# First norm by tokens, paired low-rank products, and norm squares summed on GpSimd

**Trace summary.** One profiled execution on the slowest core, in us unless ns is written; L12 is line 12 of the kernel. 1 busy time (PEld: TensorE's weight loads), 2 busy tenths in 40 slices (PEclk: granted clock), 3 DMA queues, 4 the chain that ended last, 5 costly groups with the idle time before them and its releaser, 6 DMA issues.

```text
span 2143.2 us, 41531 instructions
## 1 busy us (share of the span) xinstructions
PE 1945.3 (91%) x17523; PEld 1697.5 (79%) x17523; DVE 1183.4 (55%) x2106; ACT 490.9 (23%) x752; POOL 547.9 (26%) x512
## 2 busy tenths in 40 slices
PE   5999999999889996989999997998497889999995
PEld 3677778888865676989999985774276879999994
DVE  4318334554453207858475626899705776648353
ACT  3203211111111013322222223210213332222222
POOL 0000000000000002454545420893001355545440
PEclk8999999999977698999999998999698999999998
DMA  5022100000003011222323231210211213232321
GB/s 142 11 69 69 50 1 14 14 13 8 9 21 76 20 46 40 69 85 78 94 77 90 64 82 44 65 37 0 60 55 34 59 49 109 66 93 71 97 59 52
DMA packets 228795, 117.56 MB, mean 55 GB/s; under 512 B 26322, under 2 KB 226474, under 8 KB 228618
## 3 DMA queue, kind: packets, MB, share of 16 engines
q1 hardware_dynamic: 228633, 115.21, 19.2%
HBM read 109.23 MB, written 6.67 MB: 54 GB/s over the span
## 4 chain that ended last, share of the span: by engine, by line
PE 67%; DVE 18%; issue 9%; ACT 3%; POOL 1%; DMA 1%; DVEq 1%; ACTq 0%; SPq 0%; POOLq 0%
PE ps L761 28%; PE ps L484 28%; PE ps L574 10%; DVE arena L1603 7%; POOL wsplit L1641 1%; DVE arena L1370 1%; DVE tmp L1197 1%; DVE arena L1527 1%; DVE arena L1531 1%; DVE arena L1372 1%; DVE arena L1536 1%; DVE arena L1510 1%; DMA arena<-ffn_w_in 1%; DVE arena L1376 1%; ACT wsplit L1072 0%
## 5 line engine op out<-in xcount | busy, mean ns | idle before, releaser
L1641 POOL TENSOR_TENSOR wsplit<-arena,wsplit 128x1024 fp32r<-128x1024 f32 x152 | 363.9, 2397 | 1166.2 <-ACT wsplit L1072 1165.9
L761 PE MATMUL ps<-hsplit,wsplit 128*128 128x288 f32 x4224 | 582.2, 300 | 16.6 <-POOL wsplit L1641 15.4
L761 PEld LDWEIGHTS ps<-hsplit,wsplit 128*128 128x128 f32 x4224 | 575.4, 192 | 21.7 <-POOL wsplit L1641 17.2
L484 PE MATMUL ps<-arena 128*128 128x288 f32 (+4 forms) x2048 | 525.7, 421 | 18.3 <-ACT arena L1162 6.5
L484 PEld LDWEIGHTS ps<-arena 128*128 128x128 f32 (+4 forms) x2048 | 397.4, 195 | 145.6 <-issue 24.2
L761 PE MATMUL ps<-hidsplit,wsplit 128*128 128x288 f32 x2112 | 291.0, 300 | 20.9 <-POOL wsplit L1641 20.9
L761 PEld LDWEIGHTS ps<-hidsplit,wsplit 128*128 128x128 f32 x2112 | 288.5, 193 | 22.6 <-issue 13.3
L574 PE MATMUL ps<-arena 64*64 64x64 f32 (+2 forms) x7200 | 260.9, 227 | 21.4 <-DVE arena L1370 12.9
L574 PEld LDWEIGHTS ps<-arena 64*64 64x64 f32 x7200 | 247.0, 141 | 34.7 <-DVE arena L1370 16.7
L1072 ACT ACTIVATE wsplit<-arena 128x1024 fp32r<-128x1024 f32 x152 | 155.6, 1053 | 198.1 <-PE ps L761 72.6
L1603 DVE SCALAR_TENSOR_TENSOR arena<-arena,par 128x512 f32<-128x512 f32 x322 | 175.9, 624 | 0.1
(11 more groups left out here) (176 smaller groups left out, 1518.5 us busy)
## 6 DMA issues: line engine op xcount, KB each, us to landing
arena<-ffn_w_in SPq DMA_DIRECT2D x88, 512.0 KB, 3.8
arena<-ffn_w_out SPq DMA_DIRECT2D x48, 384.0 KB, 3.4
arena<-conv_w_in SPq DMA_DIRECT2D x16, 512.0 KB, 3.9
arena<-rwkv_wk SPq DMA_DIRECT2D x8, 512.0 KB, 5.5
arena<-rwkv_wr SPq DMA_DIRECT2D x8, 512.0 KB, 3.8
arena<-rwkv_wv SPq DMA_DIRECT2D x8, 512.0 KB, 3.8
arena<-rwkv_wo SPq DMA_DIRECT2D x8, 512.0 KB, 4.7
arena<-ffn_w_out SPq DMA_DIRECT2D x16, 256.0 KB, 2.8
```

Source lines behind the costliest of these rows:

```text
L484: ins = pe.matmul(ps[0:m, o:o + HALF], lhs, rhs[:, HALF * z:HALF * z + HALF], start=st, stop=sp)
L761: ins = pe.matmul(ps[:, s + 512 * z:s + 512 * z + HALF], lhs(u, i), rhs[:, v, j, HALF * z:HALF * z + HALF], start=i == 0 and n == 0, stop= ...
L1641: p.tensor_tensor(wsplit[:, at % 4, 1], ring[:, at % 2], wsplit[:, at % 4, 0].bitcast(F32), ALU.subtract)\
```

**Old kernel.**

| what | before |
|---|---|
| median of 3 runs (range) | 2139.02 us (2136.78 to 2141.65) |
| the profiled execution: its time, its span | 2145.0 us, 2143.2 us |
| TensorE busy, share of the span | 1945.3 us, 91% |
| VectorE busy | 1183.4 us, 55% |
| GpSimd busy | 547.9 us, 26% |
| ScalarE busy | 490.9 us, 23% |
| chain that ended last: TensorE, VectorE, issue, ScalarE | 67%, 18%, 9%, 3% |

**Computes.**

```python
def _rmsnorm(x, g):
    y = x * lax.rsqrt(jnp.mean(x * x, axis=-1, keepdims=True) + NORM_EPS)
    return y * g
...
xx = xprev - x                       # x is the normed input, xprev the token before
xr, xw, xk, xv, xa, xg = (x + xx * mix[m] for m in range(6))
r, k, v = xr @ wr, xk @ wk, xv @ wv
w_log = -softplus(-(w0 + tanh(xw @ w1) @ w2)) - 0.5     # w1 1024x64, w2 64x1024
a = sigmoid(a0 + (xa @ a1) @ a2)                        # a1 1024x64, a2 64x1024
g = sigmoid(xg @ g1) @ g2                               # g1 1024x160
...
def _conv_ffn(x, buf, w_in, dw_w, dw_b, w_out):
    h, new_buf = _causal_dwconv(x @ w_in, buf, dw_w, dw_b)
    g, u = jnp.split(h, 2, axis=-1)
    return (silu(g) * u) @ w_out, new_buf
...
for i in range(2):                   # the trunk: norms n0..n3 of layer 0, n4..n7 of layer 1
    x = x + _rmsnorm(mixer(_rmsnorm(x, gain[i, 0])), gain[i, 1])
    x = x + _rmsnorm(ffn(_rmsnorm(x, gain[i, 2])), gain[i, 3])
```

**Patch.** The first norm works on x as it lies in memory, tokens on partitions: VectorE squares and sums each row, ScalarE scales the rows by their own factor, TensorE transposes them a second time, and VectorE multiplies by the gain on the way out of PSUM. The parameter loads are shared between two queues. The k projection comes first, four tiles together, channel tile by channel tile as the mixes arrive; the products with w1 and a1 go to the two column halves of one tile, and those with w2 and a2 to the two row halves, with the latter pairs placed within the r projection. For the norms n1, n2, n3, n5, n6 and n7 ScalarE squares straight from PSUM, from x or from the finished tile, GpSimd adds squares 0 to 6 up, and TensorE sums two terms in place of eight. The feed-forward input's high and low parts are made from x and the gain, without the product in between, and weight tiles are split four tiles ahead in place of three.

```diff
@@ constants @@
-LOOK = 3
+LOOK, AHEAD = 3, 4
+SQ_NORMS = ["n1", "n2", "n3", "n5", "n6", "n7"]
@@ TensorE @@
+            def sum_terms(name):
+                i = SQ_NORMS.index(name)
+                return [(con[:, C_MEAN:C_MEAN + P], tmp[:, 3, :], [(sm["acc_add"], (KT - 2) * (i + 1))]),
+                        (con[:, C_MEAN:C_MEAN + P], tmp[:, 1, :], [(sm["acc_sq"], KT * (i + 1))])]
...
+            for kt in range(KT):
+                pe.wait_ge(sm["xm_ready"], kt + 1)
+                for j in range(RING):
+                    ins = halves(TB["k"] + j, ring[:, j, kt, :], bufA[:, kt, :], kt == 0, kt == KT - 1)
...
+            for kt in range(KT):
+                for j in range(2):
+                    ins = halves(t, lo1[:, kt, LW * j:LW * j + LW], mixed[1 + j][:, kt, :], kt == 0, kt == KT - 1, slice(LW * j, LW * j + LW))
...
+            def lo2_pair(n):
...
+                for z in range(2):
+                    o = tset(t) + 512 * z
+                    pe.matmul(ps[:, o:o + HALF], lo2[0:LW, n * P:(n + 1) * P], hwa[0:LW, HALF * z:HALF * z + HALF], start=True, stop=True)
+                    o = tset(t + 1) + 512 * z
+                    ins = pe.matmul(ps[:, o:o + HALF], lo2[LW:P, n * P:(n + 1) * P], hwa[LW:P, HALF * z:HALF * z + HALF], start=True, stop=True)
...
-            norm_sums("n1")
+            product(TB["n1"], sum_terms("n1"))
@@ ScalarE @@
+            def outputs(l):
+                name, norm_name = ("wo", "co")[l], ("n1", "n5")[l]
+                tables(ACT.Sqrt)
+                for n in range(KT):
+                    t = TB[name] + n
+                    b = {} if l == 0 else {"bias": pcol("conv_b_out", n)}
+                    take(t)
+                    square(norm_name, n, wide(t), **b)
+                    freed(f(two(mb[:, n, :]), wide(t), ACT.Identity, **b))
+                    if n in (KT - 3, KT - 2):
+                        w_hi(l, n - KT + 3)
+                root(norm_name)
...
-                                w_hi(l, at + 2 * q + z + LOOK, i)
+                                w_hi(l, at + 2 * q + z + AHEAD, i)
@@ VectorE @@
+                v.scalar_tensor_tensor(junk[0:k], xrows[0:k, g, :], 1.0, xrows[0:k, g, :], ALU.mult, ALU.mult, accum_out=ssq[0:k, g:g + 1])\
+                    .then_inc(sm["row_sq"], 1)
...
-                        v.tensor_scalar(h32[:, i - 2, :], x[:, i - 2, :], gain(split[0], i - 2), None, ALU.mult).then_inc(w["h32_ready"], 1)
...
-                        v.tensor_tensor(hsplit[:, 1, i - 3, :], h32[:, i - 3, :], hsplit[:, 0, i - 3, :].bitcast(F32), ALU.subtract)\
-                            .then_inc(w["h_lo"], 1)
+                        v.scalar_tensor_tensor(hsplit[:, 1, i - 3, :], x[:, i - 3, :], gain(split[0], i - 3), hsplit[:, 0, i - 3, :].bitcast(F32),
+                                               ALU.mult, ALU.subtract).then_inc(w["h_lo"], 1)
@@ GpSimd @@
+            def add_square(name, kt):
+                i = SQ_NORMS.index(name)
+                pool.wait_ge(sm["acc_sq"], KT * i + kt + 1)
+                if kt > 1:
+                    pool.wait_ge(sm["acc_add"], (KT - 2) * i + kt - 1)
+                p.tensor_tensor(tmp[:, 3, :], tmp[:, 0, :] if kt == 1 else tmp[:, 3, :], tmp[:, kt % 2, :], ALU.add).then_inc(sm["acc_add"], 1)
```

More of the change, by code:

```diff
@@ L305, in two, with param_rows @@
             return ap.rearrange("p (z n) -> p z n", z=2)
+        def param_rows(half):
+            parts, r = [], 0
+            for name, m in PARAMS:
+                src = a[name]
+                axes = " ".join(f"d{i}" for i in range(len(src.shape)))
+                flat = src.rearrange(axes + " -> (" + axes + ")").rearrange("(r c) -> r c", c=P)
+                at = 0
+                while at < m:
+                    g, p = (r + at) // P, (r + at) % P
+                    k = min(m - at, P - p)
+                    parts.append((rows[p:p + k, g, :], flat[at:at + k, :]))
+                    at += k
+                r += m
+            return parts[half::2]
         @block.sync
@@ L316, in _ @@
             load(xrows[0:DEC, 4, :], a["x_sample"].rearrange("b t d -> (b t) d"), xt_in[4])
[L317 to L329, removed]
+            for dst, src in param_rows(1):
+                load(dst, src, sm["par_in"])
             def load_fst(dst, l, s):
@@ L350, in weights @@
                     wtile(w, src, n)
-            weights("k", a["rwkv_wk"][0], range(KT))
+            for j in range(RING):
+                wtile(WB["k"] + j, a["rwkv_wk"][0], j)
+            for name, o, m in (("rwkv_w1", 0, LW), ("rwkv_a1", LW, LA), ("rwkv_g1", LW + LA, LG)):
+                load(lo1[:, :, o:o + m], a[name][0].rearrange("(k p) n -> p k n", p=P), sm["lo1_in"])
+            load(lo2[0:LW, :], a["rwkv_w2"][0], sm["lo2_in"])
+            load(lo2[LW:LW + LA, :], a["rwkv_a2"][0], sm["lo2_in"])
+            weights("k", a["rwkv_wk"][0], range(KT), first=RING)
             weights("r", a["rwkv_wr"][0], range(KT))
@@ L525, in gemm @@
                     product(WTILE[w], terms)
+                    if name == "r" and j + 2 < KT:
+                        lo2_pair(j + 2)
             def head_sums(t, src, pre):
@@ L544, in _, with halves @@
                 transposes(TB["par"] + t, [rows[0:min(P, NPC - P * g), g, :] for g in range(4 * t, min(4 * t + 4, NPG))])
+            for g in range(5):
+                k = P if g < 4 else DEC
+                pe.wait_ge(sm["rows_scaled"], g + 1)
+                for q in range(2):
+                    transposes(TB["hin"] + 2 * g + q, [xrows[0:k, g, (4 * q + i) * P:(4 * q + i + 1) * P] for i in range(4)])
+            def halves(t, lhs, rhs, start, stop, m=slice(0, P)):
+                for z in range(2):
+                    o = tset(t) + 512 * z
+                    ins = pe.matmul(ps[m, o:o + HALF], lhs, rhs[:, HALF * z:HALF * z + HALF], start=start, stop=stop)
+                return ins
@@ new lines, in _ @@
+            for j in range(RING):
+                begin(TB["k"] + j)
+                pe.wait_ge(w_in[j], 16)
+            for kt in range(KT):
+                pe.wait_ge(sm["xm_ready"], kt + 1)
+                for j in range(RING):
+                    ins = halves(TB["k"] + j, ring[:, j, kt, :], bufA[:, kt, :], kt == 0, kt == KT - 1)
+                    if kt == KT - 1:
+                        ins.then_inc(sm["tile_full"], 1)
+            gemm("k", bufA, None, first=RING)
+            pe.wait_ge(sm["lo1_in"], 48)
@@ new lines, in _ @@
+            t = TB["lo1"]
+            begin(t)
+            pe.wait_ge(sm["xm_ready"], 3 * KT)
+            for kt in range(KT):
+                for j in range(2):
+                    ins = halves(t, lo1[:, kt, LW * j:LW * j + LW], mixed[1 + j][:, kt, :], kt == 0, kt == KT - 1, slice(LW * j, LW * j + LW))
+            ins.then_inc(sm["tile_full"], 1)
+            for j, (o, m) in enumerate(((LW + LA, P), (LW + LA + P, LG - P))):
+                product(t + 1 + j, [(lo1[:, kt, o:o + m], mixed[3][:, kt, :], [(sm["xm_ready"], 3 * KT + kt + 1)] if j == 0 else [])
+                                    for kt in range(KT)], m=m)
@@ L554, in _ @@
[L554 to L557, removed]
+            pe.wait_ge(sm["tile_read"], TB["lo1"] + 1)
+            def lo2_pair(n):
+                t = LTILES[n]
+                begin(t)
+                begin(t + 1)
+                for z in range(2):
+                    o = tset(t) + 512 * z
+                    pe.matmul(ps[:, o:o + HALF], lo2[0:LW, n * P:(n + 1) * P], hwa[0:LW, HALF * z:HALF * z + HALF], start=True, stop=True)
+                    o = tset(t + 1) + 512 * z
+                    ins = pe.matmul(ps[:, o:o + HALF], lo2[LW:P, n * P:(n + 1) * P], hwa[LW:P, HALF * z:HALF * z + HALF], start=True, stop=True)
+                ins.then_inc(sm["tile_full"], 2)
@@ L558, in _ @@
+            lo2_pair(0)
+            lo2_pair(1)
             gemm("r", bufA, (sm["xm_ready"], 4 * KT))
@@ L782, in ffn @@
                 for kt in range(KT):
[L783 to L787, removed]
+                    if kt == KT - 1:
+                        product(TB[name], sum_terms(name))
                     pe.wait_ge(w["h_lo"], kt + 1)
@@ L826, in ffn @@
                     at += KT
+                product(TB[("n3", "n7")[l]], sum_terms(("n3", "n7")[l]))
                 pe.wait_ge(w["tails"], 4 * FT)
@@ L837, in _ @@
             norm_sums("n4")
-            gemm("glu", h, (sm["h_ready"], KT))
+            gemm("glu", h, (sm["h_ready"], 0))
             job = 0
@@ L865, in _ @@
             gemm("co", cvo, (sm["z_ready"], KT))
-            norm_sums("n5")
+            product(TB["n5"], sum_terms("n5"))
             state_turns("fst1")
             ffn(1)
-            norm_sums("n7")
             for q in range(2):
@@ L895, in tables, with square, root, high @@
                 loads[0] += 1
-            def norm(name, src, pre, eps=0, first=0, split=None):
+            def square(name, kt, src, **bias):
+                i = SQ_NORMS.index(name)
```

(133 more changed lines are left out.)

91 lines of the change are left out of this document (35 added, 56 removed).

**Forecast.** The prediction took TensorE to bound the kernel, so savings come where it waits or products vanish. Its terms summed to minus 106 us; allowing for some low-rank eviction waits in the r gemm, it forecast 2036 us, between 2010 and 2068.

**Outcome.** The edit saved 3.2% of the run time.

The kernel after took 2071.24 us (median of 4 executions, 2067.5 to 2072.21) against 2137.9 us of the kernel before beside it: 66.7 us less, a ratio of 0.9683 with a 95% interval of 0.9664 to 0.9703. The forecast was 2036 us, 2010 to 2068. The profiled execution took 2067.5 us (span 2065.7), that of the kernel before 2145.0 (span 2143.2), so the two traces differ by 77.5 us and not by 66.7.

The account below looks back on a forecast made before the run.

Parts of the forecast that it names:

- the end: Last norm, behind the second feed-forward: loses about 8 of the 11.05 us before its reciprocal, taken off the kernel's end.
- the low-rank products: 48.9 us behind the first projection's start: two of three sets, paired on array halves, need half the time; minus 18.
- the two entrances of the feed-forwards: Last output tile's read to tile loop: early squares, two-term sum and one elementwise step less save 24 us, twice.
- the front: Before TensorE's first projection product: scaling rows by token and starting k early moves that start from 43.4 to near 27; minus 16.
- behind the first feed-forward: Norm at the first feed-forward's end: loses about 8 of the 11.05 us before its reciprocal.
- The longer weight lead: Feed-forward loops, where TensorE idles 13.5 us: a weight tile more of lead saves perhaps 4 us, twice.
- The rival: Feed-forward loops: weight lead puts a ScalarE copy and GpSimd partner, 3.5 us, before each of 44 gates; plus 150; slower 0.04.

Follow-up runs that it names:

- the new front alone: The kernel before with only the first norm by tokens, k first and the low-rank products in pairs; later norms and weight lead as before: 2121.5 us, ratio 0.9913.

**Why the prediction was right in direction and 35 us too low.**

**What the gain is.** The main cause is that the norms' sums left the path. A norm had cost eight rounds of a ScalarE square and a TensorE sum after the last tile of a product, 11.05 us from the last addition of a feed-forward to the reciprocal; with the squares made while the product runs and two terms left to sum, it is 2.89 us. With the norm part of the change alone (squares summed on GpSimd, high and low parts made straight from x, weight tiles split four ahead) the kernel took 2097.85 us against 2139.54, 41.7 of the 66.7 us; with the new front alone it took 2121.5 us, 18.0 less. The two stretches between the last tile of a mixer's output projection and the feed-forward's tile loop carry the largest share, 17.8 and 17.7 of the 77.5 us between the traces. In the first, 7.8 us of it lie ahead of the norm's reciprocal (10.57 us behind the read before, 2.75 after), 4.5 between it and the first split product, and 5.5 from there to the loop, where TensorE had waited 5.46 us for the fourth weight tile and no longer does. No run separates these three. The forecast had the place and the mechanism of these right. By the traces 28.5 of its 106 us are missing: it is 9.9 short at the end, 9.7 in the low-rank products, 12.5 in the two entrances of the feed-forwards, 3.3 in the front and 2.0 behind the first feed-forward, and other stretches gave 9 more than it took.

**The step whose mechanism failed: the end.** The forecast took the 8 us that the last norm loses off the end. The reciprocal did come 8.2 us earlier after the last addition, but the end did not: from that addition to the end the kernel took 41.83 us before and 43.72 after. The outputs wait behind 88 small stores in one queue. Before, that queue was already the later one by 2.4 us (2134.26 against an eviction that ended at 2131.85), so that time taken off the computation could not move the end; now it is 12.9 us behind (2056.83 against 2043.95). And the change made the train start 2.7 us later after the addition, since its source is evicted behind the norm's root. With 44 of the stores left out, the way from the last reciprocal to the end fell from 40.08 to 30.32 us. The trace of before showed the train at full length and the output's stores behind it; the forecast read only the wait of the reciprocal. That is a miss of about 10 us.

**The low-rank pairs: right in themselves, given back around them.** The forecast took 18 us from halves of the array working side by side; half of two of the three sets in the 48.9 us that it read is 16.3. All low-rank products together now take 34.5 us, 14.4 less. The pair w1, a1 took 7.96 us where the two had taken 9.5 (at a granted clock of 0.82) and 7.9 one after the other, so the halves do overlap. But from the first projection product to the recurrence the whole gained only 8.3 us, since 4.4 went back in the k projection and 1.7 in v. The k projection, now first, took 33.85 us for its first four tiles at a granted clock of 0.92, a mean between TensorE's two levels of 1.2 and 2.4 GHz: after transposes and a wait of 3.62 us its first 4.25 us ran at 0.50 (the next four tiles took 31.3 us at 1.00). That slow start is not new; w1, which came first before, had it. Between the two halves of k TensorE waited 1.58 us for weights, since four tiles ended together and freed their ring slots together: 66.6 us for k, 62.2 before. A pair within the r projection cost 1.37 us (steps of 9.13 us, 7.76 without), not half of the 1.94 us that its two products had taken before, 0.97 each. Within a pair the two rows do run side by side, one step of 0.24 us for both; the 0.40 us more lie at the changes, where four steps (into the pair, its first, out of it, and the first behind it) are each 0.10 us longer than the rest. The v stretch took 85.9 us, at a clock of 0.92, and 84.2 before, at 0.94. The Trainium skill, on the page TensorEngine Tiling (Array Packing), section Key Properties, states that a change of tiling mode drains the engine; that fits the dearer pairs, and no run here isolates it.

**The feed-forward's entrance: 17.8 and 17.7 us, forecast 24 each.** By the forecast the first split product was to come 9.5 us after the read of the last tile, and the loop 25 us after that; they came 12.42 us after the read and another 28.03 us later, 3 us late each. The 12.42 us are 2.75 to the reciprocal, 3.75 for it, and 5.8 in which VectorE makes four scalings, three additions and the first low part; the forecast gives no rows for its 9.5, so which of them it had too small stays open. For the 28.03 us it let TensorE set the pace, 2.76 us a channel tile, and put GpSimd's additions at nothing, with no reason given. They have a price: while GpSimd adds, VectorE stands still, and operations of 0.8 us become 2.0. With GpSimd's additions there cut to 8 columns the stretch from the first split product to the loop fell from 28.03 to 23.91 us, 4.1 us in the one place and 4.2 in the other; by the medians the kernel gained 5.0 us of these 8.3. The trace of before already showed the price, ahead of the first split product, where GpSimd made low parts of weights:

```profile
804.11 4.65 POOL L1641 TENSOR_TENSOR wsplit<-arena,wsplit 128x1024 fp32r<-128x1024 f32 x2 [803.66 <-ACT wsplit L1072]
806.91 3.19 DVE L1218 SCALAR_TENSOR_TENSOR arena<-arena,par,tmp 128x576 f32<-128x576 f32 x2
```

Two scalings took 3.19 us there; where GpSimd is idle two take 1.55.

**The smaller terms.** The front came 12.7 us earlier, not 16: the transposes of the parameters waited for their last load until 16.12, and the row scaling started at 18.81. Behind the first feed-forward 2 of the 8 us went again: the state for the next stage, loaded only after the feed-forward's last transposes, held TensorE for 7.15 us and the next norm's squares with it. The longer weight lead was to give 4 us a loop by shorter waits. The first loop did lose 3.7 us, but not so: TensorE's idle time in it went from 12.7 to 13.2 us, and its busy time fell by 4.2. Of that, 2.3 us are the loop's first tile, which before followed the wait of 5.46 us and began at a granted clock of 0.50, and now follows the tile ahead of it without a pause, at 1.00. The number was luck.

**The rival did not come.** It was that the longer weight lead puts the splitting of a weight tile ahead of each of a feed-forward's 44 gates and holds them up. That would have shown in the loops, and they did not grow: the first took 424.75 us before and 421.04 after.

**What is left open.** The second loop took 414.12 us in the profiled execution, 10.1 less than before. Between the reciprocals of the norms n6 and n7 around it the profiled executions show two lengths for the same code: 419.17 in the kernel after and 417.87 with the norm part alone, but 426.76 with the 44 stores left out and 426.71 with the additions cut. TensorE is busy for 404.74 of the 419.17 us and for 412.30 of the 426.76, with the same 3051 matmuls at the same granted clock of 0.99, so its matmuls and not its waits differ. No run tells why. The 77.5 us between the traces are more than the 66.7 between the medians because the profiled execution of the kernel before lies 7.1 us above its median and that of the kernel after 3.7 below.

**What to carry to other kernels.**

Before a gain at the last operation is taken off the end, follow every queue that must drain behind it: where a train of small stores ends as late as the computation or later, a faster computation gains nothing. To put the train ahead of the critical chain or on a second queue is the obvious next step; no run here tried it. Work handed to an idle GpSimd is not free while VectorE is on the path; its length as VectorE time was an upper bound here (six additions of 1.40 us each cost a stretch 4.1 us). Give a saving from packed products only after adding what the reordering around them costs: clock at the start, ring slots freed all at once, and changes of shape between products.

**What the runs showed of the hardware that was not expected.**

GpSimd's elementwise operations and VectorE's operations with two SBUF inputs take turns whole: in the kernel after all 14 VectorE operations of 128x576 that read two SBUF tiles and began under a GpSimd addition or low part ended 0.61 or 0.62 us behind it, whatever that one's length (1.93, 2.90, 1.92 us). It is not only those: rows of the kernel after show a VectorE operation with one tile from SBUF held as well, and one with an operand in PSUM (ps) that runs on.

```profile
816.94 2.40 POOL L1768 TENSOR_TENSOR wsplit<-arena,wsplit 128x1024 fp32r<-128x1024 f32 x1
817.09 0.21 DVE L1630 TENSOR_TENSOR arena<-ps,tmp 128x64 f32<-128x64 f32 x1
817.49 2.12 DVE L1644 TENSOR_SCALAR arena<-arena,par 128x512 f32<-128x512 f32 x1 [0.19 <-DVE arena L1630]
```

The scaling of one tile takes 0.55 us where GpSimd is idle; here it ended 0.27 us behind the low part, at 819.61 against 819.34. And the end of a kernel of 2 ms can hang on the rate at which one queue issues stores of 1 and 8 KB: 88 of them took from 2026.52 to 2056.8, 0.34 us each, and with the 44 of 1 KB left out the 44 of 8 KB took 0.47 us each.
